# Expert outputs scattered to rows by token, plain loads in place of most gathers, and row numbers made by GpSimd

## What was changed

Each expert's output page, but for the last two, is now scattered by GpSimd with an indirect DMA into a second table `token_rows` of 2 x 1088 rows: row t holds the lower-slot output of token t and row 1088 + t the upper-slot one. Slots without a token get an index out of bounds and are not written. The row numbers are made by GpSimd during routing (`row_values`), listed by wider matmuls next to the token numbers, and finished by one more pair of matmuls. The table is cleared early, 17 pages more than before. `yb` and `ya` are then read by plain loads on SyncE's queue, at most two under way at a time, and the gathers behind `written` fetch only rows of the last two pages; rows with smaller indices fail the bounds check and keep what the plain load brought. The load of the final norm's gain moves ahead of the last experts' end. On VectorE the six diagonals and one weight split of the last expert move ahead of its gating multiplication, and the slot arithmetic is spread over one more expert.

```diff
     htd = nc.dram_tensor("ffn_rows", (T, D), F32).ap()
-    ysd = nc.dram_tensor("expert_rows", (SLOTS, D), F32).ap()
+    ysd = nc.dram_tensor("expert_rows", ((2 + OVER) * P, D), F32).ap()
...
+            sp.wait_ge(xturned, 2 * NE)
+            sp.wait_ge(s0, 16 * (LATE // P // 2))
+            sp.wait_ge(s1, 16 * (LATE // P // 2))
+            for i, t in enumerate(TAIL):
+                sp.wait_ge(used, max(rows_at[i][1], spent("u", NE - 2, 1)))
+                if i >= 2:
+                    sp.wait_ge(yb_in[TAIL[i - 2]], 16)
+                sp.dma_start(yb[t][0:rows_of(t), :], tkd[t * P:t * P + rows_of(t), :]).then_inc(yb_in[t], 16)
+            sp.wait_ge(s0, 16 * (LAST // P // 2))
+            sp.wait_ge(s1, 16 * (LAST // P // 2))
+            for i, t in enumerate(TAIL):
+                sp.wait_ge(used, rows_at[NT + i][1])
+                sp.wait_ge((ya_in[TAIL[i - 2]] if i >= 2 else yb_in[TAIL[NT - 2 + i]]), 16)
+                sp.dma_start(ya[t][0:rows_of(t), :], tkd[T + t * P:T + t * P + rows_of(t), :]).then_inc(ya_in[t], 16)
+                if i == 2:
+                    sp.wait_ge(used, spent("d", NE - 2, 0))
+                    sp.dma_start(gf[:, :], io["norm_final"].partition_broadcast(P)).then_inc(norm_in, 16)
             sp.wait_ge(used, len(halves))
+            sp.wait_ge(norm_in, 16)
...
             further(sp, body)
             sp.wait_ge(closed, 1)
-            sp.dma_start(gf[:, :], io["norm_final"].partition_broadcast(P)).then_inc(norm_in, 16)
             for i, t in enumerate(TAIL[:-1]):
                 r = rows_of(t)
                 sp.wait_ge(finished, i + 1)
...
+                for page in [ysd[b * P + 2 * P:b * P + 3 * P, :], tkd[b * P:b * P + P, :]]:
+                    pool.dma_start(page.rearrange("p (a c) -> p a c", c=256),
+                                   nil[:, :].unsqueeze(1).to_broadcast([P, D // 256, 256])).then_inc(cleared, 16)
+            for b in range(OVER, 2 * T // P):
+                pool.dma_start(tkd[b * P:b * P + P, :].rearrange("p (a c) -> p a c", c=256),
+                               nil[:, :].unsqueeze(1).to_broadcast([P, D // 256, 256])).then_inc(cleared, 16)
+            pool.wait_ge(cleared, 16 * CLEARS)
             pool.wait_ge(merged, 3 * STEPS)
             nc.gpsimd.iota(ioti[:, :], [[1, P]], base=0, channel_multiplier=0)
...
+                pool.wait_ge(picked, n + 1)
+                if n >= 2:
+                    pool.wait_ge(listed, n - 1)
+                for k in range(2):
+                    nc.gpsimd.tensor_tensor(turn[R, k:k + 1], eid[R, n, k:k + 1], eid[R, n, 1 - k:2 - k], ALU.subtract)
+                pool.drain()
+                nc.gpsimd.tensor_scalar(turn[R, :], turn[R, :], 0.0, float(T), ALU.is_gt, ALU.mult)
+                pool.drain()
+                for k in range(2):
+                    nc.gpsimd.tensor_tensor(rowv[R, k:k + 1], turn[R, k:k + 1], tokg[R, n:n + 1], ALU.add)
+                pool.drain()
+                for k in range(2):
+                    last = nc.gpsimd.tensor_scalar(tokoh[n % 2][R, k, 1, :], oh[R, k, n, :], rowv[R, k:k + 1], None, ALU.mult)
+                last.then_inc(rowed, 1)
             for t in range(NT):
                 r = rows_of(t)
                 pool.wait_ge(ndone, t + 1)
                 pool.dma_start(htd[t * P:t * P + r, :], nrow[t % 2][0:r, :]).then_inc(kept[t % 2], 16)
+                row_values(t)
             pool.wait_ge(kept[0], 16 * 5)
             pool.wait_ge(kept[1], 16 * 4)
             pool.wait_ge(filled, 16)
             pool.wait_ge(named, 1)
+            def scatter(n):
...
+                                        bounds_check=2 * T - 1, oob_is_err=False).then_inc(stored[n % 2], 16)
+
             for n in range(NE):
+                if n == 1:
+                    pool.wait_ge(listed, NT + 1)
                 if n >= 2:
                     pool.wait_ge(xturned, 2 * n - 2)
                 pool.indirect_dma_start(xe[n % 2][:, :], None, htd,
                                         bass.IndirectOffsetOnAxis(ap=toks[:, n:n + 1], axis=0)).then_inc(fetched[n % 2], 16)
                 if n == 0:
                     pool.sem_inc(asked, 1)
-            pool.wait_ge(xturned, 2 * NE)
+                if n >= 4:
+                    scatter(n - 4)
+            for n in range(NE - 4, NE - 2):
+                scatter(n)
             pool.wait_ge(found, 1)
-            pool.wait_ge(s0, 16 * (LATE // P // 2))
-            pool.wait_ge(s1, 16 * (LATE // P // 2))
-            pool.wait_ge(used, spent("u", NE - 2, 1))
-            for i, t in enumerate(TAIL):
-                r = rows_of(t)
-                pool.wait_ge(used, rows_at[i][1])
-                pool.indirect_dma_start(yb[t][0:r, :], None, ysd[0:LATE, :],
-                                        bass.IndirectOffsetOnAxis(ap=sidx[1][0:r, t:t + 1], axis=0),
-                                        bounds_check=LATE - 1, oob_is_err=False).then_inc(yb_in[t], 16)
...
                 r = rows_of(t)
-                pool.wait_ge(used, rows_at[NT + i][1])
+                pool.wait_ge(ya_in[t], 16)
                 pool.indirect_dma_start(ya[t][0:r, :], None, ysd,
-                                        bass.IndirectOffsetOnAxis(ap=sidx[0][0:r, t:t + 1], axis=0),
-                                        bounds_check=SLOTS - 1, oob_is_err=False).then_inc(ya_in[t], 16)
+                                        bass.IndirectOffsetOnAxis(ap=lidx[0:r, t:t + 1], axis=0),
+                                        bounds_check=(2 + OVER) * P - 1, oob_is_err=False).then_inc(late_in[t], 16)
...
                 pe.wait_ge(placed, n + 1)
+                if n < FULL:
+                    pe.wait_ge(rowed, n + 1)
+                cols = NE if n == FULL else 2 * NE
                 for k in range(2):
-                    last = nc.tensor.matmul(TB[:, 0:NE], which[n % 2][0:rows, k, :], tokoh[n % 2][0:rows, k, :],
+                    last = nc.tensor.matmul(TB[:, 0:cols], which[n % 2][0:rows, k, :],
+                                            tokoh[n % 2][0:rows, k, :, :].rearrange("p a b -> p (a b)")[:, 0:cols],
                                             start=(n == 0 and k == 0), stop=(n == FULL and k == 1), skip_group_check=True)
+                last.then_inc(listed, 1)
+
+            def enlist_rows():
+                pe.wait_ge(rowed, NT)
+                pe.wait_ge(named, 1)
+                for k in range(2):
+                    last = nc.tensor.matmul(TB[:, NE:2 * NE], which[FULL % 2][0:DEC, k, :], tokoh[FULL % 2][0:DEC, k, 1, :],
+                                            start=False, stop=(k == 1), skip_group_check=True)
                 last.then_inc(listed, 1)
 
...
             nc.tensor.matmul(OB[:, 0:NE], ones_r[:, :], ohs[:, :], start=True, stop=True).then_inc(counted, 1)
-            keep(16)
+            keep(4)
+            enlist_rows()
+            keep(8)
             pe.wait_ge(kept[0], 16 * 5)
...
                 last.then_inc(emptied, 1)
-                act.wait_ge(emptied, n + 1)
-                act.dma_start(ysd[n * P:(n + 1) * P, :], ye[n % 2][:, :]).then_inc(stored[n % 2], 16)
+                if n == NE - 2:
+                    act.wait_ge(emptied, n + 1)
+                    act.dma_start(ysd[0:P, :], ye[n % 2][:, :]).then_inc(s3, 16)
 
             def last_out():
...
-            act.wait_ge(s0, 16 * (NE // 2))
-            act.wait_ge(s1, 16 * (NE // 2) - 16)
+            act.wait_ge(s3, 16)
             act.wait_ge(s2, 32)
...
+            ve.wait_ge(listed, NT + 1)
+            nc.vector.tensor_scalar(vac[:, :], TB[:, NE:2 * NE], 0.0, float(1 << 20), ALU.is_equal, ALU.mult)
+            ve.drain()
+            nc.vector.scalar_tensor_tensor(out=rows[:, :], in0=TB[:, NE:2 * NE], scalar=-1.0, in1=vac[:, :],
+                                           op0=ALU.add, op1=ALU.add).then_inc(placed, 1)
             ve.wait_ge(asked, 1)
             split_low(2)
             split_low(3)
...
                 if n == NE - 1:
+                    for j, t in enumerate(ON_PE):
+                        last = nc.vector.tensor_scalar(dg[j][:, :], ident[:, :], wts[:, t, 0:1], None, ALU.mult)
+                    last.then_inc(diagonal, 1)
+                if n < NE:
+                    split_low(q0 + 6)
+                if n == NE - 1:
                     multiply(n)
                 if n < NE:
-                    split_low(q0 + 6)
                     split_low(q0 + 7)
                 if n < NE - 1:
...
+                    (overflow, order, translate, slots, bounds)[(n - 8) // 3]()
 
             def add_lower(t):
...
-            for j, t in enumerate(ON_PE):
-                last = nc.vector.tensor_scalar(dg[j][:, :], ident[:, :], wts[:, t, 0:1], None, ALU.mult)
-            last.then_inc(diagonal, 1)
             for t in TAIL:
                 add_lower(t)
...
                 r = rows_of(t)
-                ve.wait_ge(ya_in[t], 16)
+                ve.wait_ge(late_in[t], 16)
```

(111 more changed lines are left out.)

## What the kernel has to compute

```python
def channel_mixer(h, g, w_coarse, b_coarse, w_fine, b_fine, wg, wu, wd):
    ht = rmsnorm(h, g).reshape(B * T, D)                 # D = 1024
    idx, wts = hier_route(ht, w_coarse, b_coarse, w_fine, b_fine)   # two experts and weights a token
    return h + moe_experts(ht, idx, wts, wg, wu, wd).reshape(B, T, D)
# each expert: (silu(x @ wg[e]) * (x @ wu[e])) @ wd[e]; its rows are weighted and added by token
y = rmsnorm(h, norm_final)
```

## The kernel as it stood

| what | value |
|---|---|
| time, median of 3 | 1792.94 us (1792.88 to 1796.76) |
| profiled execution's own time | 1793.5 us |
| span of its records | 1791.8 us |
| TensorE matmul busy | 1753.0 us, 98% of the span |
| VectorE, ScalarE, GpSimd busy | 1048.2, 861.5, 117.5 us |
| mean granted TensorE clock | 0.994 |
| DMA in the last 150 us | 360 GB/s on average |

### Profiler output for the unedited kernel

One profiled execution on the slowest core, in us unless ns is written; L12 is line 12 of the kernel. 1 busy time (PEld: TensorE's weight loads), 2 busy tenths in 40 slices (PEclk: granted clock), 3 DMA queues, 4 the chain that ended last, 5 costly groups with the idle time before them and its releaser, 6 DMA issues.

```text
span 1791.8 us, 25465 instructions
## 1 busy us (share of the span) xinstructions
PE 1753.0 (98%) x10309; PEld 1556.7 (87%) x10309; DVE 1048.2 (58%) x1310; ACT 861.5 (48%) x1093; POOL 117.5 (7%) x132
## 2 busy tenths in 40 slices
PE   9999999999999999999999999989999999999996
PEld 7888888989898899999999988878888888888883
DVE  5347765433354431233243155669899999989886
ACT  4235554232543331121122133257878888888873
POOL 0010000000000020000000000010000101100022
PEclk9999999999999999999999999989999999999999
DMA  5241111111122132222231142189999999999996
GB/s 194 83 121 30 31 33 37 36 49 52 28 71 77 42 88 76 73 75 79 69 110 38 46 184 78 54 310 399 416 414 416 414 414 409 420 412 415 413 396 253
DMA packets 139530, 329.42 MB, mean 184 GB/s; under 512 B 14746, under 2 KB 91414, under 8 KB 114709
## 3 DMA queue, kind: packets, MB, share of 16 engines
q1 hardware_dynamic: 123764, 272.25, 41.0%
q0 software_dynamic: 10896, 38.74, 5.7%
q10 hardware_dynamic: 4752, 16.78, 2.3%
HBM read 285.63 MB, written 39.87 MB: 182 GB/s over the span
## 4 chain that ended last, share of the span: by engine, by line
PE 61%; DVE 1%; DMA 1%; issue 1%; POOL 0%; DVEq 0%; POOLq 0%; ACT 0%; ACTq 0%
PE banks L72 8%; PE banks L70 8%; PE banks L71 8%; PE banks L2240 7%; PE banks L2242 7%; PE banks L2241 7%; PE banks L2266 3%; PE banks L2268 3%; PE banks L2267 3%; PE banks L2119 2%; PE banks L2121 2%; PE banks L2120 2%; PE banks L2226 2%; PE banks L2250 1%; PE banks L2149 1%
## 5 line engine op out<-in xcount | busy, mean ns | idle before, releaser
L2735 DVE TENSOR_TENSOR low<-raw,hig 128x2048 fp32r<-128x2048 f32 x192 | 431.6, 2284 | 56.1 <-ACT hig L2437 54.2
L2437 ACT ACTIVATE hig<-raw 128x2048 fp32r<-128x2048 f32 x192 | 359.7, 1915 | 28.8 <-ACT ye L2510 14.5
L2240 PE MATMUL banks<-hig,xel 128*128 128x512 f32 x512 | 203.0, 397 | 0.4 <-DVE xel L2807 0.4
L2242 PE MATMUL banks<-hig,xeh 128*128 128x512 f32 x512 | 200.3, 391 | 0.0
L2241 PE MATMUL banks<-low,xeh 128*128 128x512 f32 x512 | 199.8, 390 | 0.0
L70 PE MATMUL banks<-xhi,glo 128*128 128x384 f32 (+1 forms) x552 | 180.5, 327 | 1.9 <-PEq L65 1.9
L72 PE MATMUL banks<-xhi,ghi 128*128 128x384 f32 (+1 forms) x552 | 180.8, 327 | 0.0
L71 PE MATMUL banks<-xlo,ghi 128*128 128x384 f32 (+1 forms) x552 | 180.6, 327 | 0.0
L70 PE MATMUL gproj<-xhi,glo 128*128 128x384 f32 (+1 forms) x384 | 130.1, 339 | 0.0
L72 PE MATMUL gproj<-xhi,ghi 128*128 128x384 f32 (+1 forms) x384 | 125.4, 326 | 0.0
L71 PE MATMUL gproj<-xlo,ghi 128*128 128x384 f32 (+1 forms) x384 | 125.2, 326 | 0.0
(11 more groups left out here) (490 smaller groups left out, 3489.4 us busy)
## 6 DMA issues: line engine op xcount, KB each, us to landing
raw<-in_w_e_gate_dram SPq DMA_DIRECT2D x64, 1024.0 KB, 8.1
raw<-in_w_e_up_dram SPq DMA_DIRECT2D x64, 1024.0 KB, 8.4
raw<-in_w_e_down_dram SPq DMA_DIRECT2D x64, 1024.0 KB, 7.8
graw<-in_w_in_dram SPq DMA_DIRECT2D x39, 512.0 KB, 3.8
expert_rows<-ye ACTq DMA_DIRECT2D x31, 512.0 KB, 8.4
xt<-in_x_prompt_dram SPq DMA_DIRECT2D x16, 512.0 KB, 3.7
expert_rows<-nil POOLq DMA_DIRECT2D x16, 512.0 KB, 4.1
braw<-in_w_branch_dram SPq DMA_DIRECT2D x24, 256.0 KB, 3.0
```

The lines of the kernel that those rows point to most:

```text
L2240: nc.tensor.matmul(bank[:, :], xel[n % 2][:, kk, :], wh[:, k, :], start=(kk == 0), stop=False)
L2242: last = nc.tensor.matmul(bank[:, :], xeh[n % 2][:, kk, :], wh[:, k, :], start=False, stop=(kk == KC - 1))
L2437: nc.scalar.activation(hig[q % HI][:, :], raw[q % RAW][:, :], ACT.Copy).then_inc(high, 1)
L2735: nc.vector.tensor_tensor(low[q % RAW][:, :], raw[q % RAW][:, :], hig[q % HI][:, :].bitcast(F32), ALU.subtract).then_inc(lowed, 1)
```

## Expected

TensorE bounds the experts' stage; the end hangs on nine late gathers. Gathers landing 6 us earlier, limited by sums, norms and plain loads, end it 5 to 6 us earlier: 1787.5 us predicted, range 1783.5 to 1793.0.

## On the chip

About level: a run takes 0.35% more time than it did.

| | before | after |
|---|---|---|
| time, median of 13 | 1794.01 us | 1800.01 us |
| ratio, with 95% interval | | 1.0035 [1.0028, 1.0042] |
| profiled execution, its span | 1793.5, 1791.8 us | 1803.04, 1801.4 us |
| start of the last expert's last matmul, to the end of the span | 1754.32 us, 37.5 us | 1756.22 us, 45.2 us |

The kernel became 6.0 us slower. One of the 13 executions of before took 2906.36 us; without it the median is 1793.9 us, and the ratio stands without it. The trace of after is that of the slowest of its 13 executions, so its span stands 9.6 us over the one of before. Of these, 1.9 us stand ahead of the last expert's last matmul (1.6 of them already before the transposes of the last full tile, a point that lies anywhere between 1154.9 and 1157.2 us in the traces with the change), and 7.7 us behind it.

What follows compares the result with a forecast made beforehand.

Steps and rivals of the forecast that it cites:

- The experts' stage hides what moves in it: Experts' stage: bound by TensorE, which hardly waits there, so what moves in it is hidden; no time of its own given.
- Two loads under way give about 2 us each: Plain loads: one of 512 KB landed in 3.7 us, so some 17, two under way, from 1741 us end near 1775.
- The strongest way to slower: Plain loads at 9.6 us a pair's load, or 2.6 each at best: upper rows near 1786, end near 1799; slower 0.11.
- Bounded gathers leave GpSimd's preparation as the limit: Late gathers: first prepared in 3.68 us, others about 1.3; last issued near 1773.5, landed by about 1776, 6 us earlier.
- TensorE's sums begin at 1763.5 us: Behind the last expert: sums and late identity adds take 14 to 15 us, norms keep pace, tiles ready near 1780.5.
- GpSimd's row numbers may hold back the first page: Routing: row numbers stand ahead of one listing matmul and may delay the first page by up to 1 us.

## Looking back

### Why the prediction was wrong

The change made the kernel 6.0 us slower, 1800.01 us against 1794.01; 1787.5 us, a gain, was forecast.

**The main cause is the pace of the plain loads.** The upper rows of a token used to be gathered in one go behind the last page. Now they come by plain loads, of which two may be under way, in one line behind the loads of the lower rows. The late gathers, which fetch the rows of the last two pages, each wait for their tile's load. With the waits of that pacing taken out the kernel took 1794.74 us (ratio to before 1.0008 [0.9999, 1.0018]), 5.3 of the 6.0 us less; with one load at a time it took 1821.6. The DMA engines had room: while the loads ran they moved 263 to 276 GB/s in all with two under way, and 345 to 367 without the limit. The last late gather started at 1785.34 us, 13 us after the last gather before the change (1772.38). The chain that ended last leaves the rows earlier, at the fourth late gather, which landed at 1779.3 us; behind it TensorE's sums, for a while at a granted clock of 0.70 (1780 to 1785 us), and ScalarE's norms fill the time to the end.

The steps of the prediction, one by one:

- *The experts' stage hides what moves in it.* Right. Between 1300 and 1700 us TensorE is busy without a pause in both traces, with GpSimd's scatters among its gathers.
- *Two loads under way give about 2 us each, so that the last lands near 1775 us.* This is the step that failed, a term mis-sized by a third. The 18 loads and the load of the final norm's gain began at 1734.36 us and the last landed at 1785.3: (1785.3 - 1734.4) / 19 = 2.7 us each. With one load at a time it was (1804.9 - 1734.3) / 19 = 3.7 us each, so that two under way moved 1.4 times as much as one, not twice. A load took 3.4 to 3.7 us to land alone and 4.5 to 5.2 us with a second one. The estimate halved the time of a single load (3.7 us), as if the second one were free. It also let the rows be ready when the loads land, and had no term for the late gather behind each load, which took 3.1 to 6.8 us to land. The section "Anatomy of one DMA" of the Trainium skill's page "DMA: Bandwidth & Descriptors" gives, for GpSimd's path, about 2.0 us fixed plus the bytes at 436 GB/s, which as an estimate is 3.2 us for 512 KB; the 3.4 to 3.7 us of loads alone on SyncE's queue lie a little over it.
- *The strongest way to slower: 2.6 us a load, upper rows near 1786 us, 1799 us in all.* The pace is what happened, at 2.7 us, 1785.3 and 1800.0, so the mechanism was named; its chance of 0.11 was too low, since the range leaned on a pace that no row of before showed for two loads. That the times agree so closely is in part luck: the loads were 19 and not 17 and began at 1734.4 us and not at 1741, two errors against each other, and the chain that ended last does not pass through the last row.
- *Bounded gathers leave GpSimd's preparation as the limit, and the end comes about 6 us earlier.* GpSimd's part was even shorter than forecast: with all plain loads of expert rows left out (most rows are then not read at all) the first late gather took 1.23 us on GpSimd and not 3.68, the nine ran at 1.3 us each, and the last was issued at 1768.96 us, 3.4 us ahead of before. The gain is wrong. That kernel took 1793.63 us, ratio 0.9999 [0.9990, 1.0009]. Nothing came of the earlier rows, as TensorE's late start on its sums now set the end (next step).
- *TensorE's sums begin at 1763.5 us and the tiles are ready near 1780.5.* Missed in its start. After the change the sums began at 1773.04 us. Without plain loads they began at 1768.03, because the 16 identity matmuls ahead of them, which put the lower rows into PSUM, took from 1757.03 to 1768.2, most of it at a granted clock of 0.50. Kept busy with ten transposes behind the last expert, TensorE stayed at 1.00, the sums began at 1765.44 us and the same kernel took 1789.50 us, ratio 0.9976 [0.9967, 0.9986]. So a part of the forecast gain showed only with the loads left out and the clock held, in a kernel that does not read most of its rows. The transposes were not tried with the loads in place, nor in the kernel before, so how much of the 4.1 us belongs to the change at all is open. The trace of before shows 1.00 in this stretch; that other executions of before fell too is likely from their mean clocks, 0.989 to 0.995, and is not shown.
- *GpSimd's row numbers may hold back the first page by up to 1 us.* Too small for the page, and yet little of it reached the end. TensorE waited 1.4 and 2.4 us for them in the trace, but then only 0.8 us for the first page of tokens, where it had waited 3.8 before. From the transposes of the last full tile to those of the first page it took 29.9 us instead of 28.2. The experts' matmuls behind that took 1.5 us less (569.2 us against 570.7 to the last expert's last matmul): the first of them ran at a granted clock of 1.00 from 1187 us on, where before it was 0.67 to 0.76 from 1184 to 1190. With the row numbers made on VectorE instead the kernel took 1798.67 us, 1.3 us less, with overlapping intervals.

**What the loads' bytes cost besides.** Issued all at once, the plain loads no longer held the late gathers, but the last page's store took 8.6 us to land instead of 2.04, and TensorE stood 4.4 us among the identity matmuls. Both were short again with no plain load left (2.0 and 0.95 us), at a ratio of 0.9999 against 1.0008, with intervals that overlap, so that this price is about 1 us and not settled. The store is issued by ScalarE and the loads by SyncE. The section "Issuing engines are not separate DMA queues" of the Trainium skill's page "DMA: Bandwidth & Descriptors" says that all issuers share the same 16 DMA engines and interleave there; the trace agrees, with a DMA share of 1.03 while that store was on its way. Why TensorE stands in that gap was not isolated: the profile puts it to "issue", and it took 1.3 to 4.8 us in the five traces with loads under way.

### What to carry to other kernels

A limit on transfers under way is a rate: divide the measured landing time under load, not that of a lone transfer, by their number, and follow the line to its last element before the end is forecast. Before a wait at the end is priced at its full length, see how far under it the next engine's own chain ends; here TensorE had waited 1.3 us in all for the rows that the end seemed to hang on, and rows that came earlier bought nothing until its clock was held. A plain load of everything plus a gather of a little is two dependent trips and more bytes beside the last stores, and can pay only where the first trip ends ahead of them; here, with the loads issued at once, no late gather waited for a load any more, and the kernel still took 1794.74 us against 1794.01.

### What the runs showed of the hardware

- Rows out of bounds cost GpSimd as much as rows that are fetched: 0.96 to 1.04 us on GpSimd for eight of the nine late gathers, which moved at most 0.63 MB in all, and 0.95 to 1.07 us for seven of the nine before the change, which fetched every row (4.46 MB).
- Between the last expert's matmuls and the first identity matmul TensorE stands idle for 2.2 to 2.5 us in every trace without transposes there. In the one of before the granted clock stayed at 1.00 after it; in the six with the change it fell to 0.50. Ten transposes, 1.25 us of work, kept it at 1.00 in the kernel without plain loads and were worth 4.1 us there.
- On GpSimd the seven small instructions of a tile's row values took about 2.2 us with their drains; for the last tile 3.99 us more of "issue" stood between the second and the third, 3.6 to 4.0 us in all six traces with the change where GpSimd made them. What it is was not tried.
